# Two-layer hybrid attention trunk: other tile and step orders, half of the activation remainders on GpSimd, the last layer's meta columns kept

### Which function is being tuned?

```python
def hybrid_layer(h, pos, norm_g, w_in, w_out, sinks):
    u = rmsnorm(h, norm_g)
    proj = jnp.einsum('bld,de->ble', u, w_in)              # 1024 -> 3328
    sb_q, sb_k, sb_v, sb_g, sw_q, sw_k, sw_v, sw_g = jnp.split(proj, splits, axis=-1)
    sb_o = stick_breaking_attention(sb_q, sb_k, sb_v) * silu(sb_g)          # 8 heads of 64
    sw_o = sliding_window_gqa(rope(sw_q), rope(sw_k), sw_v, sinks) * silu(sw_g)   # 8 query, 2 kv heads
    mix = jnp.concatenate([sb_o, sw_o], axis=-1)
    return h + jnp.einsum('ble,ed->bld', mix, w_out)

def reference(x, meta_tokens, norm_g, w_in, w_out, sinks, final_norm_g):
    h = jnp.concatenate([meta, x], axis=1)
    for l in range(2):
        h = hybrid_layer(h, pos, norm_g[l], w_in[l], w_out[l], sinks[l])
    return rmsnorm(h, final_norm_g)[:, 16:]               # the meta tokens are dropped
```

### What does the change do?

Six things change together. (1) The last layer computes the 16 meta columns of all tiles. (2) The low pass of the first two tiles is no longer put last: each of the 8 steps has its three matmuls together. (3) GpSimd makes the remainder of both first weight tiles, and the odd ones of the four `UL` parts of every chunk and layer; there are two semaphores for `UL`. (4) In the first layer's start the second weight tile is split before the first chunk's norm, and the input transposes and copies of blocks 4 to 8 stand elsewhere. (5) Among the sliding-window units each fill task is taken as it is, ahead of the unit's value step, where its rope additions and weight splits stood behind that step, and `SD 0` and one output addition move back. (6) At the layers' boundary the next weights are split ahead of the second chunk's norm, and norm rows stand at other places among the projections.

```diff
--- before.py
+++ after.py
@@ -123,12 +123,13 @@
     c0, c1, c2 = (norm_pieces(c, 0) for c in range(3))
     v, g = proj_of("v", 0), proj_of("g", 0)
     steps = [S[0], T[0], C[0], S[1], T[1], C[1], S[2], T[2], C[2], S[3], T[3], ("in_root", 0), ("in_refine", 0)]
-    steps += [("in_row", 0), C[3], ("split_w", 0), T[4], T[5]]
-    spread = {c0[0]: [S[4]], c0[2]: [S[5]], c0[4]: [C[4]], c0[5]: [S[6]], c0[7]: [C[5]], c0[8]: [S[7]], c0[10]: [S[8]]}
+    steps += [("in_row", 0), C[3], ("split_w", 0), ("split_w", 1), T[4], T[5]]
+    spread = {c0[0]: [S[4]], c0[2]: [S[5]], c0[5]: [S[6]], c0[8]: [S[7]], c0[10]: [S[8]]}
     for step in c0:
         steps += [step] + spread.get(step, [])
-    steps += [C[6], ("in_root", 1), ("in_refine", 1)] + v[0] + [T[8], ("in_row", 1), ("in_row", 2), ("split_w", 1)]
-    spread = {c1[1]: [C[7]], c1[6]: g[0], c1[8]: [C[8]]}
+    steps += [C[4], C[5], ("in_root", 1), ("in_refine", 1)] + v[0]
+    steps += [T[6], ("in_row", 1), ("in_row", 2), T[7], C[6]]
+    spread = {c1[1]: [C[7]], c1[6]: g[0] + [T[8]], c1[8]: [C[8]]}
     for step in c1:
         steps += [step] + spread.get(step, [])
     return steps + c2[:7] + v[1] + c2[7:] + g[1] + v[2] + g[2]
@@ -217,26 +218,23 @@
                  15: low((1, 0), (1, 1)) + high((2, 0), (2, 1)),
                  16: [("gate", 1)] + high((1, 3), (2, 2)) + low((1, 2), (1, 3)),
                  17: low((2, 0), (2, 1), (2, 2))}
-        out = fill[0] + [("SZ", 0), ("SD", 0)] + fill[1] + [("SZ", 1)]
+        out = fill[0] + [("SZ", 0)] + fill[1] + [("SZ", 1), ("SD", 0)]
         fill = fill[2:]
         for n in range(len(UNITS)):
-            task = fill.pop(0) + (fill.pop(0) if n == 0 else [])
-            late = [step for kind in ("rope_add", "split_w") for step in task if step[0] == kind]
-            ropes = [step for step in task if step[0] in ("rope_high", "rope_low")]
             if n + 1 < len(UNITS):
                 out.append(("SD", n + 1))
             out += [("ST", n, part) for part in (("main", "meta") if UNITS[n][1] != META_UNIT else ("meta",))]
-            out += extra.get(n, []) + ropes + [step for step in task if step not in late + ropes]
+            out += extra.get(n, [])
+            for _ in range(2 if n == 0 else 1):
+                out += fill.pop(0)
             if n + 2 < len(UNITS):
                 out.append(("SZ", n + 2))
-            elif n + 1 == len(UNITS):
-                out.append(("add", 1, 0))
-            out += [("SAV", n)] + late
+            out.append(("SAV", n))
             if n == len(UNITS) - 2:
                 out.append(("add", 0, 0))
         for rest in fill:
             out += rest
-        return out + [("gate", 2), ("split", 2, 3), ("split_low", 2, 3)]
+        return out + [("gate", 2), ("split", 2, 3), ("add", 1, 0), ("split_low", 2, 3)]
 
     def merge(weighted, fill, lead, pace=1.0):
 
@@ -290,7 +288,7 @@
     return {(KT - 1, 0): [("norm", 0, 1)],
             (KT - 2, 1): c0[:5],
             (KT - 1, 1): c0[5:],
-            (KT - 2, 2): [("norm", 1, 1), ("split_w", TILES)]}.get((i, c), [])
+            (KT - 2, 2): [("split_w", TILES), ("norm", 1, 1)]}.get((i, c), [])
 
 
 def out_steps(i, c):
@@ -306,10 +304,10 @@
 
 
 
-WITHIN = {("proj", TILES - 2, 1): {4: [("norm", 0, 1)], 7: [("norm_row", 0, 1)]},
-          ("proj", TILES - 2, 2): {5: [("norm", 1, 1)]},
-          ("proj", 0, 0): {4: [("norm_row", 1, 0), ("in_turn", 6)], 6: [("in_turn", 7)]},
-          ("proj", 1, 0): {1: [("norm", 2, 0)], 7: [("norm_row", 2, 0)]}}
+WITHIN = {("proj", TILES - 2, 1): {4: ("norm", 0, 1), 7: ("norm_row", 0, 1)},
+          ("proj", TILES - 2, 2): {5: ("norm", 1, 1)},
+          ("proj", TILES - 1, 2): {4: ("norm_row", 1, 1)},
+          ("proj", 1, 0): {1: ("norm", 2, 0), 5: ("norm_row", 2, 0)}}
 NORM_BLOCK = [100, 128, 128]
 LAYER_STEPS = [layer_steps(l == 0, l + 1 == DEPTH) for l in range(DEPTH)]
 STEPS = LAYER_STEPS[-1]
@@ -541,7 +539,7 @@
         norm_row = Tally(sem("norm_row"), 3, -3)
         u_scaled = Tally(sem("u_scaled"), 3 * KT)
         uh_made = Tally(sem("uh_made"), 12)
-        ul_made = Tally(sem("ul_made"), 12)
+        ul_made = [Tally(sem("ul_made_v"), 6), Tally(sem("ul_made_g"), 6)]
         qh_made, kh_made = Tally(sem("qh_made"), 3 * PAIRS), Tally(sem("kh_made"), 3 * PAIRS)
         q_in, k_in, v_in = (Tally(sem(s), 3 * PAIRS) for s in ("q_in", "k_in", "v_in"))
         g_act, g_in = (Tally(sem(s), 6 * PAIRS) for s in ("g_act", "g_in"))
@@ -845,35 +843,21 @@
                     width = CHUNKS[c][1]
                     if j == IN_TILES:
                         pe.wait_ge(ml_made.sem, ml_made.at(l, max(split_count(c, part, True) for part in range(4))))
-                    first, late = 0, c == 0 and j < 2
-                    if c == 0 and l + 1 == DEPTH and (j >= IN_TILES or ORDER[j][0] in ("q", "g", "sq", "sg")):
-                        first = META
-                    uses = slice(CHUNKS[c][0] + first, CHUNKS[c][0] + width)
-                    out_columns = bank[:, first:width]
-
-                    def pass_low(k):
-                        return pe.matmul(out_columns, WL[:, j % 2, k, :], UH[:, k, uses], start=False, stop=(k == KT - 1))
-
                     for k in range(KT):
-                        for within in WITHIN.get(step, {}).get(k, []):
-                            if within[0] == "in_turn":
-                                if l == 0:
-                                    in_turn(within[1])
-                            elif 0 < l + within[2] < DEPTH:
-                                (norm if within[0] == "norm" else norm_rows)(l, *within[1:])
                         if j == 0 and k % 2 == 0:
-                            pe.wait_ge(ul_made.sem, ul_made.at(l, 4 * c + k // 2 + 1))
+                            low_made = ul_made[k // 2 % 2]
+                            pe.wait_ge(low_made.sem, low_made.at(l, 2 * c + k // 4 + 1))
+                        if step in WITHIN and k in WITHIN[step]:
+                            kind, chunk, ahead = WITHIN[step][k]
+                            if 0 < l + ahead < DEPTH:
+                                (norm if kind == "norm" else norm_rows)(l, chunk, ahead)
                         for u in (UH, UL):
-                            pe.matmul(out_columns, WH[:, j % 2, k, :], u[:, k, uses],
+                            pe.matmul(bank[:, 0:width], WH[:, j % 2, k, :], u[:, k, chunk_uses(c)],
                                       start=(k == 0 and u is UH), stop=False)
-                        if k == 0 and c == 0 and not late:
+                        if k == 0 and c == 0:
                             pe.wait_ge(wl_made.sem, wl_made.at(l, j + 1))
-                        if not late:
-                            ins = pass_low(k)
-                    if late:
-                        pe.wait_ge(wl_made.sem, wl_made.at(l, j + 1))
-                        for k in range(KT):
-                            ins = pass_low(k)
+                        ins = pe.matmul(bank[:, 0:width], WL[:, j % 2, k, :], UH[:, k, chunk_uses(c)],
+                                        start=False, stop=(k == KT - 1))
                     ins.then_inc(proj_full.sem, 1)
 
                 def turn_v(step):
@@ -1384,13 +1368,13 @@
                         .then_inc(u_scaled.sem, 1)
 
             def low(l, c, part, ahead):
-                if l + ahead == DEPTH:
+                if l + ahead == DEPTH or part % 2:
                     return
                 dve.wait_ge(uh_made.sem, uh_made.at(l, 4 * c + part + 1 + 12 * ahead))
                 dve.wait_ge(u_scaled.sem, u_scaled.at(l, KT * (c + 3 * ahead) + 2 * (part + 1)))
                 rows = SPLIT_ROWS[part]
                 dve.tensor_tensor(UL[:, rows, chunk_uses(c)], mix[:, rows, chunk_uses(c)],
-                                  UH[:, rows, chunk_uses(c)].bitcast(F32), ALU.subtract).then_inc(ul_made.sem, 1)
+                                  UH[:, rows, chunk_uses(c)].bitcast(F32), ALU.subtract).then_inc(ul_made[0].sem, 1)
 
             def in_copy(b):
                 nq = n_queries(b)
@@ -1428,7 +1412,7 @@
                     if l or j >= 2:
                         dve.wait_ge(wl_made.sem, wl_made.at(l, j - 1))
                     dve.tensor_copy(WH[:, j % 2, :, :], w_raw[:, j % 2, :, :]).then_inc(wh_made.sem, 1)
-                    if l or j:
+                    if l or j >= 2:
                         dve.wait_ge(wh_made.sem, wh_made.at(l, j + 1))
                         dve.wait_ge(wl_made.sem, wl_made.at(l, j))
                         dve.tensor_tensor(WL[:, j % 2, :, :], w_raw[:, j % 2, :, :], WH[:, j % 2, :, :].bitcast(F32),
@@ -1699,10 +1683,25 @@
         @block.gpsimd
         def _(pool):
 
-            pool.wait_ge(wh_made.sem, wh_made.at(0, 1))
-            pool.wait_ge(w_landed[0].sem, landed(0))
-            pool.tensor_tensor(WL[:, 0, :, :], w_raw[:, 0, :, :], WH[:, 0, :, :].bitcast(F32), ALU.subtract)\
-                .then_inc(wl_made.sem, 1)
```

(19 more changed lines are left out.)

### What did one profiled run look like?

The page is one execution under the profiler, slowest core; times in us unless marked ns, Lnnn a source line. Parts: engine busy times, 40 slices in busy tenths (PEclk is TensorE's granted clock), DMA queues, the critical chain, the costliest instruction groups (busy, mean ns, idle before and its releaser), DMA issues.

```text
span 1213.2 us, 22513 instructions
## 1 busy us (share of the span) xinstructions
PE 1174.4 (97%) x8922; PEld 1074.2 (89%) x8922; DVE 688.3 (57%) x1370; ACT 435.8 (36%) x1189; POOL 2.6 (0%) x5
## 2 busy tenths in 40 slices
PE   6999999999999999999989999999999999999998
PEld 6988888988888888899989888888888888888998
DVE  6646464455457567754574564655544855766533
ACT  7323333333344344521231333333334433554113
POOL 0000000000000000000000000000000000000000
PEclk9999999999999999999999999999999999999999
DMA  6611010101021021141321110101011212104203
GB/s 213 219 36 36 19 36 18 36 19 36 21 56 44 23 57 50 41 172 35 141 70 54 34 36 19 36 19 36 18 36 25 64 36 45 49 14 171 70 5 140
DMA packets 101687, 69.31 MB, mean 57 GB/s; under 512 B 37824, under 2 KB 95168, under 8 KB 101584
## 3 DMA queue, kind: packets, MB, share of 16 engines
q1 hardware_dynamic: 100720, 66.55, 18.2%
q10 hardware_dynamic: 864, 1.32, 0.4%
HBM read 49.82 MB, written 12.71 MB: 52 GB/s over the span
## 4 chain that ended last, share of the span: by engine, by line
PE 89%; DVE 5%; issue 2%; ACT 2%; DMA 1%; SPq 0%; ACTq 0%; DVEq 0%
PE psum L867 41%; PE psum L855 20%; PE psum L917 7%; PE psum L946 6%; PE psum L929 6%; PE psum L978 2%; PE psum L1043 1%; PE psum L990 1%; PE psum L1015 1%; PE psum L1008 1%; DVE mix L1382 1%; DMA vT<-in_x 1%; PE psum L959 1%; PE psum L888 1%; DVE UL L1392 1%
## 5 line engine op out<-in xcount | busy, mean ns | idle before, releaser
L867 PE MATMUL psum<-UH,WH 128*128 128x384 f32 (+2 forms) x1632 | 538.5, 330 | 10.1 <-DVE UL L1392 4.9
L867 PE MATMUL psum<-UL,WH 128*128 128x384 f32 (+2 forms) x1632 | 524.6, 321 | 0.0
L855 PE MATMUL psum<-UH,WL 128*128 128x384 f32 (+2 forms) x1632 | 517.9, 320 | 0.0
L867 PEld LDWEIGHTS psum<-UH,WH 128*128 128x128 f32 x1632 | 308.4, 189 | 19.9 <-issue 9.0
L867 PEld LDWEIGHTS psum<-UL,WH 128*128 128x128 f32 x1632 | 309.1, 189 | 0.1
L855 PEld LDWEIGHTS psum<-UH,WL 128*128 128x128 f32 x1632 | 308.3, 189 | 0.0
L1255 ACT ACTIVATE PT<-psum 128x512 f32<-128x512 f32 (+5 forms) x260 | 116.7, 492 | 20.0 <-PE psum L929 18.3
L1246 ACT ACTIVATE X<-psum 128x264 f32<-128x264 f32 (+9 forms) x240 | 91.1, 431 | 78.2 <-PE psum L917 77.8
L1514 DVE TENSOR_TENSOR_SCAN X<-X,stick 16x16 f32<-16x16 f32 (+5 forms) x144 | 100.4, 736 | 24.7 <-ACT X L1246 24.3
L929 PE MATMUL psum<-ident,X 128*128 128x128 f32 x576 | 91.1, 283 | 3.7 <-ACT Vn L1209 2.7
L1517 DVE TENSOR_TENSOR_SCAN X<-X 128x352 f32<-128x352 f32 (+4 forms) x96 | 86.3, 939 | 7.7 <-ACT X L1246 7.7
(11 more groups left out here) (171 smaller groups left out, 1000.7 us busy)
## 6 DMA issues: line engine op xcount, KB each, us to landing
w_raw<-in_w_in SPq DMA_DIRECT2D x36, 512.0 KB, 3.8
h_spill<-X SPq DMA_DIRECT2D x16, 520.0 KB, 6.5
X<-h_spill SPq DMA_DIRECT2D x16, 520.0 KB, 5.2
w_raw<-in_w_in SPq DMA_DIRECT2D x32, 256.0 KB, 3.7
w_raw<-in_w_out SPq DMA_DIRECT2D x16, 256.0 KB, 2.9
w_raw<-in_w_out SPq DMA_DIRECT2D x32, 128.0 KB, 3.2
vT<-dvT SPq DMA_DIRECT2D x40, 50.0 KB, 2.0
vT<-dvT SPq DMA_DIRECT2D x40, 48.0 KB, 2.0
```

Of the source, the lines that this page charges most:

```text
L855: return pe.matmul(out_columns, WL[:, j % 2, k, :], UH[:, k, uses], start=False, stop=(k == KT - 1))
L867: pe.matmul(out_columns, WH[:, j % 2, k, :], u[:, k, uses], start=(k == 0 and u is UH), stop=False)
```

### How long did it take before?

| | before |
|---|---|
| median of 3 runs | 1214.91 us (1212.6 to 1215.04) |
| profiled execution, its own time | 1215.04 us |
| its span in the trace | 1213.2 us |
| TensorE matmul busy (PE) | 1174.4 us, 97% |
| TensorE weight load busy (PEld) | 1074.2 us, 89% |
| VectorE busy (DVE) | 688.3 us, 57% |
| ScalarE busy (ACT) | 435.8 us, 36% |
| GpSimd busy (POOL) | 2.6 us, 0% |
| granted TensorE clock, share of full speed | 0.994 |
| chain of waits, share by engine | PE 89%, DVE 5%, issue 2%, ACT 2%, DMA 1% |

### What did the forecast say?

The prediction took TensorE, busy for 97% of the span, to bound the kernel nearly everywhere the change acts. Its terms, +3.8, -2.5, -1 and +2 us, summed to +2.3 us: 1217.2 us, range 1210.5 to 1223.5.

### What happened to the run time?

The edit cost 3.4% of the run time.

| | before | after |
|---|---|---|
| median | 1214.67 us (1212.6 to 1215.04) | 1255.28 us (1254.5 to 1256.42) |
| ratio | | 1.0339, 95% interval 1.0321 to 1.0356 |
| span in the trace | 1213.2 us | 1253.4 us |
| TensorE busy | 1174.4 us | 1196.2 us |
| VectorE busy | 688.3 us | 684.7 us |

The account below looks back on a forecast made before the run.

Parts of the forecast that it names:

- The added columns: Last layer, 24 tiles whose first chunk grows by 16 columns: 576 matmuls at 6.7 ns each, +3.8 us, with no slack.
- The window stage: Sliding-window units, both layers: VectorE meets rope additions, which wait for a transfer, before peaks and values TensorE needs; +2 us.
- the row on `P_early`: TensorE's waits in the sliding-window units: rows like this one, 2.2 us, were to grow as VectorE meets rope additions first.
- The layers' boundary: Between the layers, TensorE's 3.2 us wait while VectorE splits the next weights before adding the last output tile: -1 us.
- The start: First 36 us, most of the 4.9 us of UL waits: GpSimd subtracts beside VectorE, second weight split in front; -2.5 us.

### Why was the prediction wrong?

It forecast 1217.2 us; 1255.28 us were measured. **The main cause is the order of the sliding-window stage:** with that order alone put back the changed kernel took 1225.23 us, 30.0 of the 40.6 us; put alone into the kernel before, it made that 1242.62 us, 28 us slower. By the traces of the two window stages about half are longer waits of TensorE (8.1 us before, 22.7 after) and about half TensorE's clock after those waits (1.7 us of full-speed time lost before, 18.8 after); the two differences make 31.7 us, a little more than either run measured. The order's 30.0 us, the 7.3 us of the layers' boundary and the 3.3 us of the added columns, both below, add up to the 40.6.

**The added columns, forecast at +3.8 us: held.** The columns alone made the kernel before 3.3 us slower (2.1 to 4.5).

**The window stage, forecast at +2 us: the term that was mis-sized, by a factor of about 15.** The mechanism named, VectorE meeting added work before the peaks and values that TensorE needs, is right in kind, but two things were left out of its price. First, the score peak starts a chain through three engines: VectorE's peak, ScalarE's exponentials, and only then may TensorE overwrite the score bank or VectorE weigh. In the kernel before, the splits and additions ran while ScalarE made the exponentials; ahead of the peak they delay the whole chain, and VectorE afterwards idles where it used to do them. At one such place a split of 1.9 us lengthened TensorE's wait from 0.65 to 2.56 us, and VectorE idled for 1.51 us behind the peak. With only these steps put back behind the value step the kernel took 1236.88 us, 18.4 us less. Second, the moved first weighing step and the output addition, which the prediction did not price, are by difference the other 11.7 us. TensorE's wait for that weighing (`P_early`) was 1.1 us long in each layer and became 3.0 us: VectorE now idles for 2.31 us at a gate that ScalarE has yet to make, and weighs only behind it; the kernel before weighed ahead of that gate. The longest wait for the output addition went from 1.0 to 1.8 us. So the row on `P_early`, which the prediction put down to the rope additions, grew for another reason: with these put back it stayed at 3.0 us.

**TensorE's clock: missing from the sum.** The prediction added waits at their own length. In the traces a wait can also take the clock with it: after 2.56 us of idling the granted clock stood at 0.50 for the next six microseconds. With idle transposes in the five longest waits of each layer, which bring nothing earlier that TensorE waits for, the clock of the window stages stayed at 1.00 and the kernel took 1243.92 us, 11.4 us less. The trace of the kernel before could have told it: behind the 3.2 us wait at the layers' boundary, the busy time by stretches of the kernel before has

```profile
609.00:612.00 3.00, 0.47 (x5) 0.27 (x3) 2.26 (x6) 0.57 (x2) 0.00 (x0) 1.00 0.44 178
612.00:618.00 6.00, 5.34 (x22) 5.24 (x23) 5.31 (x10) 0.42 (x1) 0.00 (x0) 0.72 0.81 233
```

That is 28% of six microseconds, 1.7 us, on top of the wait. The Trainium skill, "TensorE: Matmul & The Clock Gate", "What's actually happening", says that the array's clock has two states, 1.2 and 2.4 GHz, and that the lower is the default which activity lifts. The trace after agrees: 0.50 from 514 to 520 us, behind the wait of 2.56 us, and 1.00 from 508 to 512 us, ahead of it.

**The layers' boundary, forecast at -1 us: wrong sign.** With the window order and the boundary's steps put back the kernel took 1217.95 us, 7.3 us less than with the window order alone put back; waits and clock at the boundary account for 4.6 of it, and how much of the rest is chance of the clock in the start stays open. TensorE now makes the second chunk's norm row in the middle of the last output tile, and VectorE refines that norm only after the weight split that was moved ahead of it. VectorE's timeline of the changed kernel there:

```profile
619.79 2.01 DVE L1376 TENSOR_TENSOR UL<-mix,UH 128x800 fp32r<-128x800 f32 x1
...
622.05 2.03 DVE L1414 CAST WH<-w_raw 128x1024 fp32r<-128x1024 f32 x1
624.12 1.23 DVE L1418 TENSOR_TENSOR WL<-w_raw,WH 128x1024 fp32r<-128x1024 f32 x1
625.26 0.15 DVE L1347 SCALAR_TENSOR_TENSOR small<-psum,small 128x3 f32<-128x3 f32 x1
```

The split ends at 625.3 us, and TensorE waits 3.6 us for the refined norm (L1353) with the rest of the tile still to do. The prediction priced the boundary by the subtractions that VectorE loses, and did not follow what now stands ahead of this norm.

GpSimd has a hand in these waits. The remainder (`UL`) and the cast in these rows lie beside its subtractions and took 2.01 and 2.03 us, where 0.98 and 0.69 us are usual: 2.4 us more ahead of the refined norm. A second wait, 1.2 us for the third chunk's norm row, which now stands two steps earlier in its tile, follows a refinement that took 1.71 us beside GpSimd, where others took 0.16. With the boundary put back it took 1.74 us, and TensorE did not wait for it. No run has the moved boundary steps without GpSimd's remainders, so their share stays open.

**The start, forecast at -2.5 us: no gain.** TensorE's waits on the low parts there are 3.1 us on GpSimd and 1.4 us on VectorE, where they were 3.9 us on VectorE alone. No run put the start back by itself, but the first matmul of the window scores shows it: it begins at 398.3 to 400.3 us in the three traces with the old start and at 398.6 to 401.3 us in the five with the new one. GpSimd makes two weight remainders, until 18.3 us, before its first activation remainder, and both engines are slowed by one another:

```profile
L1689 POOL TENSOR_TENSOR WL<-w_raw,WH x2: 2757/2964/3172, 12.4 to 15.2; 128x1024 fp32r<-128x1024 f32 x2
```

One alone took 2.38 us before; the two take 2.76 and 3.17 us, and VectorE's remainder at 18.7 us took 2.33 us. Without the moved window and boundary steps, the start, the regrouped low pass and GpSimd's remainders together cost next to nothing: with window order and boundary put back and these three kept, the kernel took 1.0037 of before (1.0023 to 1.005), and the added columns alone make 1.0027 of it (1.0017 to 1.0037).

### What carries over to other kernels?

When work moves within an engine's queue, ask what starts behind it: ahead of an instruction that opens a chain through other engines it cost its full length here (a split of 1.9 us lengthened a wait by 1.91 us), in the gap while the others work it cost TensorE nothing. Price a wait of a busy TensorE by what the trace shows behind the wait too, the stretch at half clock: by the traces it about doubled the loss here, and filling the waits gave back 11.4 us of it. An engine that took over half of another's work gained nothing where it queued that work behind a longer job.

### What did the runs show of the hardware?

The fall of the clock is not a fixed price. In the changed kernel the wait on `P_early` was 3.04 us long in the first layer's window stage and 3.03 us in the second's; a clock of 1.00 followed the first, 0.51 the second:

```profile
406.00:416.00 10.00, 6.70 (x46) 6.34 (x45) 3.41 (x13) 3.15 (x13) 0.00 (x0) 1.00 0.01 2
...
1016.00:1020.00 4.00, 0.70 (x10) 0.31 (x8) 2.54 (x10) 1.93 (x11) 0.00 (x0) 0.88 0.00 0
1020.00:1026.00 6.00, 6.00 (x21) 5.90 (x22) 0.33 (x2) 0.86 (x2) 0.00 (x0) 0.51 0.01 3
```

GpSimd can slow VectorE beside it: the weight cast that takes 0.69 us alone took 2.03 us, and an 800-element remainder of 0.98 us took 2.01 us. VectorE gave 12 activation remainders and one weight remainder away, yet its busy time fell only from 688.3 to 684.7 us. In these rows the one that starts second is held up. A VectorE instruction on two columns, begun behind a GpSimd subtraction, ended with it, at 639.85 and 639.83 us:

```profile
638.01 1.82 POOL L1696 TENSOR_TENSOR UL<-mix,UH 128x768 fp32r<-128x768 f32 x1 [14.47 <-ACT UH L1076]
638.14 1.71 DVE L1350 SCALAR_TENSOR_TENSOR small<-small 128x2 f32<-128x2 f32 x1
```

VectorE's remainder at 15.1 us began just ahead of GpSimd's second weight subtraction and took its usual 0.99 us, and the subtraction took 3.17 us. The Trainium skill, "GPSIMD Engine Reference", "1. Specifications", says that the two share their SBUF interfaces and contend where VectorE runs in a two-port mode or reads two SBUF inputs. The slowed remainder and the slowed refinement read two SBUF inputs and agree with it; the cast reads one, and no run here shows in which mode it ran. The norm's scaling, with one input in PSUM, kept its pace (four in 2.25 us at 12.9 us, beside GpSimd's first subtraction).
